# Closing the last two blocks on other engines, and a rule for where ScalarE's table changes stand

## The edit

It has two parts. In `arrange`, an operation that would change ScalarE's table becomes a candidate only when TensorE has been given work up to at least 0.6 us beyond the time at which the operation could start; if no engine has a candidate, the rule is off for one choice. In the closing of the last two blocks, the centring is written as two halves; block 14's scale goes to ScalarE and its add to GpSimd, in halves; block 15 is scaled and added by VectorE as before, and its variance operations stand between the two halves of its centring.

```diff
--- before.py
+++ after.py
@@ -142,6 +142,7 @@
 
         choice = {e: None for e in self.ENGS}
         table = None
+        patience = 1
         stale = set(self.ENGS)
         while any(todo.values()):
             for e in self.ENGS:
@@ -151,12 +152,18 @@
                         break
                     t = ready_at(op)
                     if t is not None:
-                        cand.append((max(t, free[e]), op))
+                        t = max(t, free[e])
+                        if op.tab in (None, table) or patience == 0 or free["pe"] >= t + 0.6:
+                            cand.append((t, op))
                 choice[e] = None
                 if cand:
                     first = min(c[0] for c in cand)
                     cand = [c for c in cand if c[0] <= first + 0.1]
                     choice[e] = cand[0] if e == "pe" else min(cand, key=lambda c: (urgent[id(c[1])], c[1].pos))
+            if all(c is None for c in choice.values()):
+                patience = 0
+                continue
+            patience = 1
             e = min((x for x in self.ENGS if choice[x] is not None), key=lambda x: choice[x][0])
             t, op = choice[e]
             todo[e].remove(op)
@@ -1328,20 +1335,36 @@
             S.add("dve", lambda e: e.tensor_scalar(out=nmr[sl][:, 1:2], in0=bst[sl][:, 0:1], scalar1=-1.0 / D, scalar2=None, op0=ALU.mult),
                   reads=[("bst0", sl)], writes=[("nmr1", sl)], us=0.17)
 
-        def centred():
-            S.add("dve", lambda e: e.scalar_tensor_tensor(out=hc[:, :], in0=hres[sl][:, :], scalar=nmr[sl][:, 1:2], in1=lng_bc[:, :],
+        def centred(i):
+            cols = slice(512 * i, 512 * i + 512)
+            S.add("dve", lambda e: e.scalar_tensor_tensor(out=hc[:, cols], in0=hres[sl][:, cols], scalar=nmr[sl][:, 1:2], in1=lng_bc[:, cols],
                                                           op0=ALU.add, op1=ALU.mult),
-                  reads=hk + [("nmr1", sl), "lng"] + ([] if spare else [("bst2", sl)]), writes=hn, us=1.25)
-
-        def ends():
-            for i, cols in enumerate([slice(0, 512), slice(512, D)]):
-                S.add("dve", lambda e, cols=cols: e.scalar_tensor_tensor(out=hres[sl][:, cols], in0=hc[:, cols], scalar=nmr[sl][:, 0:1],
-                                                                         in1=lnb_bc[:, cols], op0=ALU.mult, op1=ALU.add),
-                      reads=hn + [("nmr0", sl), "lnb"] + hk, writes=[("hn", sl, i)], us=0.69, after=hk)
-                S.add("sp", lambda e, cols=cols: e.dma_start(out=y_d[n * 128:(n + 1) * 128, cols], in_=hres[sl][:, cols]),
-                      reads=[("hn", sl, i)], writes=[("y", n, i)], dma=1.0)
+                  reads=hk + [("nmr1", sl), "lng"] + ([] if spare else [("bst2", sl)]),
+                  writes=[("hc", sl, i)], after=hn, us=0.69)
+
+        def store(i, cols):
+            S.add("sp", lambda e: e.dma_start(out=y_d[n * 128:(n + 1) * 128, cols], in_=hres[sl][:, cols]),
+                  reads=[("hn", sl, i)], writes=[("y", n, i)], dma=1.0)
+
+        def ends(i):
+            cols = slice(512 * i, 512 * i + 512)
+            S.add("dve", lambda e: e.scalar_tensor_tensor(out=hres[sl][:, cols], in0=hc[:, cols], scalar=nmr[sl][:, 0:1],
+                                                          in1=lnb_bc[:, cols], op0=ALU.mult, op1=ALU.add),
+                  reads=hn + [("hc", sl, i), ("nmr0", sl), "lnb"] + hk, writes=[("hn", sl, i)], us=0.69, after=hk)
+            store(i, cols)
+
+        def scaled(i):
+            cols = slice(512 * i, 512 * i + 512)
+            S.add("act", lambda e: e.activation(out=hres[sl][:, cols], in_=hc[:, cols], func=AF.Identity, scale=nmr[sl][:, 0:1]),
+                  reads=hn + [("hc", sl, i), ("nmr0", sl)] + hk, writes=[("hs", sl, i)], us=0.65, after=hk)
+
+        def added(i):
+            cols = slice(512 * i, 512 * i + 512)
+            S.add("pool", lambda e: e.tensor_tensor(out=hres[sl][:, cols], in0=hres[sl][:, cols], in1=lnb_bc[:, cols], op=ALU.add),
+                  reads=[("hs", sl, i), "lnb"], writes=[("hn", sl, i)], us=1.2)
+            store(i, cols)
         if k >= NTB - 2:
-            return resid, square, rstd_, shift, norm, gain, shift_, neg_mean, centred, ends
+            return resid, square, rstd_, shift, norm, gain, shift_, neg_mean, centred, ends, scaled, added
         return [resid, square, rstd_, shift, norm, gain]
 
     last = []
@@ -1394,10 +1417,11 @@
         advance()
     S.fixed = True
     out_unit(*outs.pop(0))
-    RESID, SQUARE, RSTD, SHIFT, NORM, GAIN, ADD, NEG, CENTRED, ENDS = range(10)
-    for b, stage in ((0, RESID), (0, SQUARE), (0, NEG), (0, CENTRED), (0, RSTD), (1, RESID), (1, SQUARE), (1, NEG), (1, CENTRED),
-                     (1, RSTD), (0, ENDS), (1, ENDS)):
-        last[b][stage]()
+    RESID, SQUARE, RSTD, SHIFT, NORM, GAIN, ADD, NEG, CENTRED, ENDS, SCALED, ADDED = range(12)
+    for b, stage, *args in ((0, RESID), (0, SQUARE), (0, NEG), (0, CENTRED, 0), (0, CENTRED, 1), (0, RSTD), (0, SCALED, 0), (0, ADDED, 0),
+                            (1, RESID), (1, SQUARE), (1, NEG), (1, CENTRED, 0), (1, RSTD), (0, SCALED, 1), (0, ADDED, 1), (1, CENTRED, 1),
+                            (1, ENDS, 0), (1, ENDS, 1)):
+        last[b][stage](*args)
     assert not outs
 
     S.add("sp", lambda e: e.nop(), reads=[("y", n, i) for n in range(NTB) for i in range(2)])
```

## What the kernel has to compute

```python
# per core: x (2048, 1024) f32
proj = h @ w_in[l]
q, k, v, g_attn, glu, g_conv, gates = jnp.split(proj, SPLITS, axis=-1)
o = diff_attention(q, k, v, lam, rel_bias)      # exp on ScalarE
o = rms_norm(o, subln_w[l]) * (1.0 - lambda_init)
y_attn = (o * silu(g_attn)) @ w_attn_proj[l]
u = a * sigmoid(bgate)
u = layer_norm(causal_depthwise_conv(u, conv_w[l], conv_b[l]), conv_ln_g[l], conv_ln_b[l])
y_conv = (silu(u) * silu(g_conv)) @ w_conv_proj[l] + b_conv_proj[l]
merged = sigmoid(gate_attn) * y_attn + sigmoid(gate_conv) * y_conv
out = merged @ w_out[l]
h = layer_norm(DEEPNORM_ALPHA * h + out, post_ln_g[l], post_ln_b[l])
```

## Where the time went without the edit

| what | value |
|---|---|
| time, median of 3 runs | 656.89 us (656.51 to 657.5) |
| the profiled execution: time, span of its slowest core | 657.15 us, 655.6 us |
| spans of the eight cores | 652.0 to 655.6 us |
| busy: PE, ACT, DVE, POOL | 609.7 (93%), 303.6, 299.6, 210.2 us; granted clock 0.985 to 0.989 |
| chain that ended last: PE, DMA, DVE, issue | 73%, 7%, 6%, 6% |
| end of the last matmul, of the last VectorE operation, core 3 | 645.65, 652.07 us |
| GpSimd's add of two 128x512 f32 tiles at L1263, mean of 24 | 1367 ns |
| data of the last four stores, 256 KB each: peak rate, last slice with traffic | 394 GB/s, about 654.0 us |
| ScalarE table loads at L815, L829, L856 | 4, 3 and 1, 1283 ns each |

### Profiler output for the unedited kernel

How to read it: one execution, slowest core, us unless ns; L and a number is a source line. 1 busy time by engine, 2 the same in 40 slices (tenths; PEclk the granted TensorE clock), 3 DMA queues, 4 the chain that set the end, 5 groups by cost and what they waited for, 6 DMA issues and landing times.

```text
span 655.6 us, 12783 instructions; the slowest of 8 cores (652.0 to 655.6 us)
## 1 busy us (share of the span) xinstructions
PE 609.7 (93%) x4384; PEld 317.4 (48%) x4384; DVE 299.6 (46%) x534; ACT 303.6 (46%) x461; POOL 210.2 (32%) x211
## 2 busy tenths in 40 slices
PE   4897999999999998999989988799999999999993
PEld 1342444455555555555545544344444444476771
DVE  1131621214655555536473848522248346544365
ACT  0221111367787768766885784222234233224341
POOL 8000000003171315222442456842222222227851
PEclk9997999999999999999999999899999999999998
DMA  8994283011401113111011817397025023112421
GB/s 110 168 160 64 72 139 66 12 47 48 84 19 37 50 37 53 44 48 45 1 36 36 129 32 128 58 163 168 0 65 161 32 65 116 77 33 96 131 97 64
DMA packets 29515, 49.06 MB, mean 75 GB/s; under 512 B 6251, under 2 KB 21004, under 8 KB 29068
## 3 DMA queue, kind: packets, MB, share of 16 engines
q0 software_dynamic: 9152, 19.93, 20.4%
q1 hardware_dynamic: 20300, 28.32, 14.8%
HBM read 50.13 MB, written 9.18 MB: 90 GB/s over the span
## 4 chain that ended last, share of the span: by engine, by line
PE 73%; DMA 7%; DVE 6%; issue 6%; POOL 4%; ACT 3%; DVEq 0%; SPq 0%; ACTq 0%; POOLq 0%
PE pd L580 19%; PE pd L1360 8%; PE pd L1244 8%; PE pd L1246 8%; PE pd L1033 7%; PE pd L1000 5%; DMA xT<-xt 4%; PE pd L1250 4%; PE pd L1248 4%; PE pd L757 4%; PE pd L1008 3%; DMA lamt<-lambda_qk 2%; ACT pT L1018 1%; DVE ycf L835 1%; PE pd L604 1%
## 5 line engine op out<-in xcount | busy, mean ns | idle before, releaser
L1018 ACT ACTIVATE pT<-pd 128x1024 bf16<-128x1024 f32 (+3 forms) x160 | 139.6, 901 | 41.5 <-PE pd L1008 20.2
L1033 PE MATMUL pd<-vaug,pT 128*128 128x130 bf16 x1088 | 88.6, 221 | 0.2 <-ACT osb L573 0.2
L1255 ACT ACTIVATE sg<-pd 128x512 f32<-128x512 f32 (+1 forms) x80 | 36.4, 507 | 99.0 <-PE pd L1250 96.4
L580 PE MATMUL pd<-xT,wh 128*128 128x512 bf16 x336 | 79.3, 379 | 2.5 <-DVE rstd L1076 0.7
L1033 PEld LDWEIGHTS pd<-vaug,pT 128*128 128x128 bf16 x1088 | 66.5, 98 | 26.2 <-issue 18.6
L1263 POOL TENSOR_TENSOR mergedT<-sg,sg 128x512 bf16<-128x512 f32 (+1 forms) x40 | 45.1, 1131 | 97.1 <-DVE sg L1260 95.3
L1244 PE MATMUL pd<-xT,wg 128*128 128x512 bf16 (+1 forms) x320 | 63.0, 340 | 1.4 <-ACT sg L1255 0.5
L1258 DVE TENSOR_TENSOR sg<-pd,sg 128x512 f32<-128x512 f32 (+1 forms) x40 | 23.3, 583 | 86.5 <-ACT sg L1255 86.2
L1246 PE MATMUL pd<-xT,wg 128*128 128x512 bf16 (+1 forms) x320 | 62.6, 339 | 0.0
L580 PE MATMUL pd<-xT,wab 128*128 128x512 bf16 x256 | 58.6, 392 | 4.0 <-DVE vaug L574 4.0
L1000 PE MATMUL pd<-qT,kT 64*128 64x512 bf16 (+3 forms) x320 | 56.8, 354 | 2.2 <-ACT pT L1018 2.2
(11 more groups left out here) (121 smaller groups left out, 801.9 us busy)
## 6 DMA issues: line engine op xcount, KB each, us to landing
xres<-x SPq DMA_DIRECT2D x16, 512.0 KB, 4.0
y<-hres SPq DMA_DIRECT2D x14, 512.0 KB, 2.7
u<-upad SPq DMA_DIRECT2D x192, 33.8 KB, 1.9
wg<-w_gate POOLq DMA_DIRECT2D x8, 512.0 KB, 9.7
wh<-w_head POOLq DMA_DIRECT2D x3, 768.0 KB, 8.2
u<-upad SPq DMA_DIRECT2D x64, 33.7 KB, 1.9
xT<-xt POOLq DMA_DIRECT2D x8, 256.0 KB, 15.8
wab<-w_ab POOLq DMA_DIRECT2D x4, 512.0 KB, 17.3
```

The lines of the kernel that those rows point to most:

```text
L580: ins = e.matmul(ps[bank][:, :], w[:, c, c0:c0 + 128], xT[:, c, t * 512:(t + 1) * 512], start=(c == 0), stop=(c == KC - 1))
L1018: S.add("act", us=0.2 + 2 * ncol / 1230, fn=lambda e: e.activation(out=pT2[pi][:, :, 0:ncol], in_=pdv[:, :, 0:ncol], func=AF.Exp, scale=SC ...
L1033: ins = e.matmul(ps[bank][:, col:col + 130], pT2[pi][:, c, rr * 128 - c0:(rr + 1) * 128 - c0], vaug[:, j, h, :], start=(j == 0 and first), ...
L1255: S.add("act", lambda e, i=i, sg=sg: e.activation(out=sg[sl][:, 0:w], in_=ps[bk[i]][:, 0:w], func=AF.Sigmoid), writes=[("sg%d" % (i + 1), ...
```

## On the chip

The edit saved 0.65% of the run time.

| kernel | time, us | against before |
|---|---|---|
| before | 656.70 (655.72 to 657.50) | |
| the change | 652.68 (652.58 to 652.90) | 0.9935, 95% interval 0.9923 to 0.9947 |

The account below looks back on a forecast made before the run. TensorE was taken to bound the kernel almost throughout, busy 93% of the span. From 656.9 us, 0.6 for the tail and 0.5 for the table loads came off: 655.8 us, between 654.3 and 657.1.

Parts of the forecast that it names:

- The gain of the rule: Attention stage: ScalarE's eight 1.28 us table loads can cause TensorE's 2.2 us pT waits and part of 1.7 for th; 0.5 us.
- with either sign possible: Attention stage: the 0.5 us could be gain or loss, since a changed choice on ScalarE reorders what follows on other engines.
- The gain of the closing: Tail after the last matmul, about 645.65 us: VectorE's chain ends 0.8 us sooner, of which 0.6 us is kept.
- Two of its steps: Tail: variance operation starts near 648.35 instead of 648.82; block 14 leaves VectorE, taking 0.8 us off its end.
- goes through GpSimd after the power, 1.37 us: Tail: block 14's second half is added on GpSimd after the power, priced by the merge's 512-wide add.
- The stores: Tail: block 14's second store goes ahead of block 15's two, three close together; 0.6 us kept of 0.8.

## Looking back

### Why the prediction was wrong

**The main cause of the measured outcome.** The rule in `arrange` alone took the kernel from 656.9 to 651.8 us, and the time is gained in the attention stage, where TensorE no longer waits as much: on the slowest cores its waits from 184 to 440 us fell from 17.7 to 12.5 us. On five of the eight cores they fell by about 4 us, and a second stretch at half the clock, which had cost 1.7 us, was gone too. The new closing alone made the kernel 1.2 us slower (658.0 us). The measured 4.0 us are a gain of 5.0 less a loss of about 1. The forecast was 0.5 us for the rule and 0.6 for the closing, both gains, 655.8 us in all, between 654.3 and 657.1; the measured 652.68 us lie below that range.

**The gain of the rule, forecast 0.5 us, measured 5.0.** I sized the term by the waits that a late table load can cause directly: 2.2 us in which TensorE waited for ScalarE's exponentials, and a part of 1.7 us behind a tanh. As the size of the loads themselves that bound was good: with the old order and no loads at all the kernel took 655.8 us, 1.1 us less. The step that failed is the one after it, "with either sign possible": I priced the reordering at nothing on balance, and it was the main term. Without loads the old order took 655.8 us and the new one 652.1, so 3.7 us come from the order of the instructions and not from the loads. Waits of TensorE for results of VectorE, which I had left out of the sum but for one, belong to that term.

How a rule about loads moves other work is seen at the second return to tanh. Before, on ScalarE, the load, the tanh and then the three copies that empty the accumulators of a finished tile:

```profile
254.86 1.93 ACT L1018 ACTIVATE pT<-pd 128x1024 bf16<-128x1024 f32 x2
256.81 1.28 ACT L829 ACT_TABLE_LOAD   x1
258.11 0.81 ACT L829 ACTIVATE th<-ycf,hb,hg 128x512 f32<-128x512 f32 x1
258.83 1.12 ACT L573 COPY osb<-pd 128x390 f32<-128x390 f32 x3
```

After, the copies come first, and the load 6.6 us behind their start:

```profile
255.05 1.93 ACT L1025 ACTIVATE pT<-pd 128x1024 bf16<-128x1024 f32 x2
257.63 1.15 ACT L580 COPY osb<-pd 128x390 f32<-128x390 f32 x3 [0.65 <-PE pd L1040]
...
264.19 1.28 ACT L836 ACT_TABLE_LOAD   x1
```

ScalarE's order differs first at 184 us, by one exponential of attention ahead of the first logarithm; VectorE's and GpSimd's differ first here, at 259 and 261 us. From here on the orders differ in many places up to the merge, and TensorE's waits from 340 to 390 us shrink from 3.6 to 0.2 us, far from the place where the rule first acted. The eight loads are four pairs, each a logarithm's and that of the return to tanh. With the rule for the first three pairs only, the kernel took 652.3 us, so it's enough that the order changes early. The fourth logarithm stood as late as with the rule throughout, and its return to tanh 1.6 us earlier; holding this last return back adds nothing that can be measured. Which of the moved instructions matters was not isolated: it stays open whether the copies' place or something behind it gives the 3.7 us, and whether another rule with no aim at all could give as much.

**The gain of the closing, forecast 0.6 us, measured a loss of 1.2.** Two of its steps were right, as the kernel without GpSimd's additions shows. There the variance operation follows the square's accumulator closely (it starts 0.2 us behind it), VectorE is free of block 14, and its end came 5.60 us after the start of block 15's residual instead of 6.31, 0.7 us sooner where I had 0.8. The step that failed is "goes through GpSimd after the power, 1.37 us": I priced the additions for GpSimd and for the stores, and not for VectorE. GpSimd's first addition began at 641.74 us and ended at 643.00; VectorE's centring half began at 641.79 and ended at 643.55, 0.55 us after the addition. It takes 0.75 us by itself. Both variance operations had to wait for it, until 643.48, though the square's accumulator was read by 642.65. The second addition, 644.93 to 646.19, lies the same way over the first of the two ends, which took 1.66 us and ended at 646.73, again 0.54 us after the addition; the other end took its usual 0.75. Without the additions the kernel took 650.4 us instead of 652.7. The stores, which I charged with 0.2 us, cost nothing: from VectorE's end to the end of the span it is 3.5 us before and after.

The Trainium skill, SBUF — State Buffer, in its section on the two separate sides of the memory, says that a VectorE operation with two SBUF inputs and a GpSimd operation that reads SBUF share a pair of ports under an exclusive lock: whichever starts first has it for the whole instruction, and "the other fully blocks". The trace agrees in both places to within 0.2 us: the operation of VectorE that starts second takes 1.76 and 1.66 us, and the rest of the addition plus its own 0.75 us make 1.96 and 1.87. By that rule the loss could have been forecast: both new additions start while VectorE has such operations to do on the chain that ends the kernel. A hint stood in the rows of before as well: GpSimd's power took 0.97 us beside VectorE's ends, which read two tensors of SBUF, and 0.55 beside VectorE's residual, which reads one from PSUM.

### What to carry to other kernels

Work moved from VectorE to GpSimd near the end of a kernel isn't free for VectorE: price it as if both engines were one, wherever VectorE's operation reads two tensors from SBUF, as its centring and its ends do here. A rule that changes where a statically ordered schedule places one instruction changes everything behind it; size it by all waits of the limiting engine in the stretches behind, not by those of the instruction itself, and give it a wide range. And test such a rule against its stated aim: here taking the table loads out gave 1.1 us, and the rule 5.0. When an experiment switches a rule off for one instruction, look in its trace where that instruction stands: here a logarithm did not go back.

### What the runs showed of the hardware

- A VectorE scalar_tensor_tensor on two 128x512 f32 tiles of SBUF takes 0.75 us, and 1.76 when GpSimd's addition of 1.26 us begins 0.05 us ahead of it, 1.66 when it begins 0.14 us ahead. VectorE's residual, which reads one tensor from PSUM, took 1.22 us with and without a GpSimd operation beside it. ScalarE's scale of 128x512 was not slowed: 0.70 us with 0.4 us of it beside the addition, and 0.71 without it.
- GpSimd's power on one column took 0.55 us beside that residual and 0.92 to 0.97 beside VectorE operations on two SBUF tensors.
- Eight table loads of 1283 ns on ScalarE, 10.3 us of its time, cost the kernel 1.1 us in one order and nothing that can be measured in another.
- Five of eight cores before had two stretches at half of TensorE's clock around the end of attention, 3.4 us of full speed lost, and three had one, 1.7 us; with the rule throughout, alone or with the new closing, all eight had one.
